# A decoder layer: last projection slot by token halves, two best by counted comparisons, first gather by halves

## What was changed

The last slot runs all products of the first half, then those of the second, with the router product of block 2 and the first half's transposes in between; the residual add and the copies into newT go by half. The choice compares each logit with the other three of its row (160 elements for 10 rows), masks the upper triangle, and counts wins and losses. The matmul for the largest count gets a bank of its own behind the ranks. TensorE gets three products whose results nobody reads (keep_busy). The first gather accumulates half by half, and the expert weights move behind the first xeT. The `window` constant starts at 1.

```diff
-            new_xT(3)
+            for h in range(HALF):
+                add_out(1, 3, (h,))
+                last_xT(h)
...
-            step(TR(best1, le, AX.X, ALU.max), TR(g_best, lg, AX.X, ALU.max))
-            step(TT(hit, le, per_group(best1), ALU.is_equal), TT(g_hit, lg, per_half(g_best), ALU.is_equal))
...
-            step(TT(hot1, hot1, hot2, ALU.add))
-            TT(wide_mask, hot1, per_group(g_hot), ALU.mult).then_inc(small_dve, 1)
...
+            step(TT(wins, rows_of(logits).unsqueeze(3).to_broadcast([P, ROWS, EG, EG]),
+                    rows_of(logits).unsqueeze(2).to_broadcast([P, ROWS, EG, EG]), ALU.is_ge))
+            step(TT(wins, wins, of("upper").rearrange("p (a b) -> p a b", a=EG).unsqueeze(1).to_broadcast(
+                [P, ROWS, EG, EG]), ALU.mult))
+            step(TR(rows_of(won), wins, AX.X, ALU.add),
+                 TR(rows_of(lost), wins.rearrange("p r a b -> p r b a"), AX.X, ALU.add))
+            step(TT(lost, lost, won, ALU.subtract))
+            step(TT(hot_by_half, lost.rearrange("p (h n) -> p h n", h=HALF),
+                    of("limit").unsqueeze(1).to_broadcast([P, HALF, NG + NE]), ALU.is_lt))
+            TT(wide_mask, hot_e, per_group(g_hot), ALU.mult).then_inc(small_dve, 1)
...
-            own(nc.vector.tensor_scalar(pos[:, :, 0:NE], pos[:, :, 0:NE], -1.0, None, ALU.add))
...
+                    if half_ready is not None and half == 0:
+                        last.then_inc(half_ready, 1)
...
+                    if first and c == 0:
+                        weights()
...
+            def keep_busy(n):
+
+                nc.tensor.matmul(bank[3][:, 0:n], ident, small[:, 0:n], start=True, stop=True)
+
+            def last_slot(dst):
+
+                first = 2 * (SLOTS_OUT - 1)
+                for half in range(HALF):
+                    for part in range(2):
+                        pe.wait_ge(halves_split, 2 * SLOTS_QKV * HEAD_GROUPS + first + part + 1)
+                        for kk in range(2):
+                            k = KD - 4 + 2 * part + kk
+                            last = split_product(bank[dst + half][:, :], (oT_hi, oT_lo), (w_hi, w_lo), k,
...
+                        if half == 1 and part == 0:
+                            new_xT(3, (0,))
+                    if half == 0:
+                        last.then_inc(last_half_full, 1)
+                        route(2)
+                last.then_inc(halves_used, 2)
...
-            route(2)
-            new_xT(3)
+            new_xT(3, (1,))
             route(3).then_inc(parts_ready, 1)
             pe.wait_ge(parts_moved, 1)
             add_quarters(bank[5], hid, NG + NE).then_inc(routed_pe, 1)
+            for _ in range(2):
+                keep_busy(512)
...
-            nc.tensor.matmul(bank[1][:, NE:3 * NE], ones, masks, start=False, stop=False, skip_group_check=True)
-            nc.tensor.matmul(bank[1][:, 2 * NE:3 * NE], ones, mask[:, 0, :], start=False, stop=True,
+            nc.tensor.matmul(bank[1][:, NE:2 * NE], ones, mask[:, 0, :], start=False, stop=True,
                              skip_group_check=True).then_inc(routed_pe, 1)
+            for half in range(HALF):
+                last = nc.tensor.matmul(bank[2][:, 0:NE], ones, mask[:, half, :], start=half == 0, stop=half == 1)
+            last.then_inc(routed_pe, 1)
+            keep_busy(384)
...
+                def first_gather():
+
+                    for half in range(HALF):
+                        pe.wait_ge((pickD_half, pickD_ready)[half], 1)
+                        for k in range(4):
+                            last = nc.tensor.matmul(bank[GATHER_BANKS[0]][:, k * P:(k + 1) * P],
+                                                    x_rows(half, k), pickD[:, half, :], start=(half == 0 and k == 0),
+                                                    stop=(half == HALF - 1 and k == 3), skip_group_check=True)
+                    last.then_inc(g_full, 1)
```

More of the change, by code:

```diff
@@ L76 @@
 for _name, _n in (("gT", 3 * KD), ("relT", HEADS), ("onehot", 384), ("ident", P), ("tri", P), ("ones", P),
-                  ("strict", P), ("window", CAP), ("ramp", 4), ("steps", 4), ("wf", KD * FOX + 24),
+                  ("strict", P), ("window", CAP), ("upper", 16), ("limit", NG + NE), ("steps", 4), ("wf", KD * FOX + 24),
                   ("wr", KD * (NG + NE) + 12), ("bf", HALF * FOX), ("rb", HALF * (NG + NE)), ("add4", NG + NE)):
@@ L104, in small_table @@
     put("add4", r[:, None] % QUAD == np.arange(NG + NE)[None, :])
-    put("window", np.tile(np.arange(CAP), (P, 1)))
-    put("ramp", np.tile([4, 3, 2, 1], (P, 1)))
+    put("window", np.tile(1 + np.arange(CAP), (P, 1)))
+    put("upper", np.tile(np.triu(np.ones((4, 4)), 1).reshape(1, -1), (P, 1)))
+    put("limit", np.tile(np.arange(4)[None, :] - np.array([2, 1, 1, 1, 1])[:, None], (P, 1, 1)))
     put("steps", np.tile([CAP, 2 * CAP, 3 * CAP], (P, 1)))
@@ L220, in layer @@
         tri_ones = small[:, COLS["tri"].start:COLS["ones"].stop]
-        window, ramp, gT = of("window"), of("ramp"), of("gT")
+        window, gT = of("window"), of("gT")
         wf, wr = of("wf"), of("wr")
@@ L289, in layer @@
         xt_full = sem("xt_full")
+        last_half_full, pickD_half = sem("last_half_full"), sem("pickD_half")
         xt_moved_act, xt_moved_dve = sem("xt_moved_act"), sem("xt_moved_dve")
@@ L316, in layer @@
         LAST_BANKS = (0, 1, 6, 7)
-        XT_BANK = {0: 4, 1: 6, 2: 6, 3: 0}
+        XT_BANK = {0: 4, 1: 6, 2: 6}
+        LAST_XT_BANK = (0, 6)
         OUT_BANKS = {(0, 0): 0, (0, 1): 2, (0, 2): 0, (0, 3): 2, (1, 0): 4, (1, 1): 6, (1, 2): 0, (1, 3): 2}
@@ L586, in _, with new_x @@
                     period(h, s, True)
-            def new_x(cb):
-                for h in range(HALF):
+            def new_x(cb, halves=range(HALF)):
+                for h in halves:
                     act.wait_ge(x_added, 2 * cb + h + 1)
@@ L594, in new_x, with last_xT @@
                                          accum_out=ssq[:, 2 + 4 * h + cb:3 + 4 * h + cb]).then_inc(squares, 1)
+            def last_xT(h):
+                act.wait_ge(xt_full, 6 + 2 * h + 1)
+                nc.scalar.activation(newT[:, 12:14, h * P:(h + 1) * P],
+                                     tokens_of(bank[LAST_XT_BANK[h]][:, :])[:, :, h * P:(h + 1) * P],
+                                     ACT.Copy).then_inc(xt_moved_act, 1)
             def new_xT(cb):
@@ L617, in _ @@
             new_xT(2)
-            new_x(3)
-            new_xT(3)
+            for h in range(HALF):
+                new_x(3, (h,))
+                last_xT(h)
             root(4)
@@ L854, in _, with add_out @@
                     period(h, s, True)
-            def add_out(kind, cb):
+            def add_out(kind, cb, halves=range(HALF)):
                 i = OUT_ORDER.index((kind, cb, 2 * kind + 1))
-                dve.wait_ge(halves_used, 2 * (SLOTS_IN + i + 1))
-                for h in range(HALF):
+                if halves[0] == 0 and i == SLOTS_OUT - 1:
+                    dve.wait_ge(last_half_full, 1)
+                else:
+                    dve.wait_ge(halves_used, 2 * (SLOTS_IN + i + 1))
+                for h in halves:
                     to, of_x, product = x_old(h, cb), x_old(h, cb), bank[OUT_BANKS[kind, cb] + h][:, :]
@@ L898, in _, with last_xT @@
                     new_xT(2)
-                if i in (9, 11, 13, 15):
+                if i in (9, 11, 13):
                     add_out(1, (i - 9) // 2)
-            new_xT(3)
+            def last_xT(h):
+                dve.wait_ge(xt_full, 6 + 2 * h + 2)
+                nc.vector.tensor_copy(newT[:, 14:16, h * P:(h + 1) * P],
+                                      tokens_of(bank[LAST_XT_BANK[h] + 1][:, :])[:, :, h * P:(h + 1) * P]).then_inc(
+                                          xt_moved_dve, 1)
+            for h in range(HALF):
+                add_out(1, 3, (h,))
+                last_xT(h)
             dve.wait_ge(squares, HALF + 8)
@@ L914, in _ @@
             TT, TR = nc.vector.tensor_tensor, nc.vector.tensor_reduce
+            ROWS = HALF * (1 + NG)
             ALL4 = [P, HALF, NG, EG]
@@ L925, in per_group, with rows_of @@
                 return v.unsqueeze(3).to_broadcast(ALL4)
[L927 to L934, removed]
+            def rows_of(v):
+                return v.rearrange("p (r e) -> p r e", e=EG)
+            flat = rt[:, :, :].rearrange("p h n -> p (h n)")
+            wins = flat[:, 0:16 * ROWS].rearrange("p (r a b) -> p r a b", a=EG, b=EG)
+            logits, lost, won, hot = (flat[:, 160 + 40 * n:200 + 40 * n] for n in range(4))
+            best, sums = flat[:, 0:ROWS], flat[:, 16:16 + ROWS]
+            over = less[:, :, :].rearrange("p h n -> p (h n)")
+            exp_e = by_group(less[:, :, 4:20])
+            hot_by_half = hot.rearrange("p (h n) -> p h n", h=HALF)
+            hot_e, g_hot = by_group(hot_by_half[:, :, NG:]), hot_by_half[:, :, 0:NG]
+            sums_by_half = sums.rearrange("p (h r) -> p h r", h=HALF)
```

(81 more changed lines are left out.)

## The program it belongs to

```python
x = x + jnp.concatenate([fo, mo], axis=-1) @ w_out[l]
h = rmsnorm(x, ffn_norm_g[l])
g_logits = (t @ w_group_router) + b_group_router
group = jnp.argmax(g_logits, axis=-1)
e_logits = jnp.einsum('td,dge->tge', t, w_expert_router) + b_expert_router   # of the group chosen
p_exp = jax.nn.softmax(e_logits, axis=-1)
top_p, top_i = lax.top_k(p_exp, EXPERT_TOPK)
top_p = top_p / jnp.sum(top_p, axis=-1, keepdims=True)
...
hid = jax.nn.silu(jnp.einsum('td,edf->tef', t, w_gate)) * jnp.einsum('td,edf->tef', t, w_up)
y = jnp.einsum('tef,efd->td', hid * combine[:, :, None], w_down)
```

## Where the time went without the edit

| what | us |
|---|---|
| median of 3 runs | 901.77 (901.22 to 902.71) |
| the profiled execution | 900.66 |
| its span in the trace | 898.9 |
| TensorE busy | 848.8 (94%) |
| VectorE busy | 363.8 (40%) |
| ScalarE busy | 257.0 (29%) |

### Profiler output for the unedited kernel

How to read it: one execution, slowest core, us unless ns; L and a number is a source line. 1 busy time by engine, 2 the same in 40 slices (tenths; PEclk the granted TensorE clock), 3 DMA queues, 4 the chain that set the end, 5 groups by cost and what they waited for, 6 DMA issues and landing times.

```text
span 898.9 us, 11251 instructions
## 1 busy us (share of the span) xinstructions
PE 848.8 (94%) x4130; PEld 528.0 (59%) x4130; DVE 363.8 (40%) x624; ACT 257.0 (29%) x400; POOL 40.8 (5%) x42
## 2 busy tenths in 40 slices
PE   6999999999999999995999999999999999989993
PEld 4788888888888888873435344353443533535431
DVE  6364664555565476645112313022221231231306
ACT  6564554554564364532004010010100101001004
POOL 1102130021002000000000000000000000000000
PEclk9999999999999999997999999999999999999997
DMA  9986656547546677764999999999999999999962
GB/s 333 385 278 187 203 174 217 179 140 240 178 143 188 228 285 280 281 231 191 337 418 388 363 424 418 419 422 419 422 421 420 421 421 421 423 419 422 422 262 94
DMA packets 67647, 281.25 MB, mean 313 GB/s; under 512 B 4736, under 2 KB 4896, under 8 KB 44960
## 3 DMA queue, kind: packets, MB, share of 16 engines
q1 hardware_dynamic: 66400, 276.61, 79.6%
q0 software_dynamic: 1216, 4.24, 1.6%
HBM read 278.69 MB, written 2.14 MB: 312 GB/s over the span
## 4 chain that ended last, share of the span: by engine, by line
PE 91%; DVE 4%; issue 1%; ACT 1%; DMA 1%; DVEq 0%; SPq 0%; ACTq 0%
PE bank L1342 25%; PE bank L1095 13%; PE bank L1097 13%; PE bank L1096 13%; PE bank L1372 12%; PE bank L1319 7%; PE bank L1297 2%; DVE y_sum L1025 2%; PE bank L1144 1%; PE bank L1298 1%; PE bank L1176 1%; PE bank L1153 1%; DMA ring<-in_w_in 1%; DVE hid L1032 1%; PE bank L1362 1%
## 5 line engine op out<-in xcount | busy, mean ns | idle before, releaser
L741 DVE TENSOR_TENSOR w_lo<-ring,w_hi 128x1024 fp32r<-128x1024 f32 x128 | 164.0, 1286 | 117.5 <-ACT w_hi L499 117.1
L499 ACT ACTIVATE w_hi<-ring 128x1024 fp32r<-128x1024 f32 x128 | 133.7, 1058 | 116.9 <-PE bank L1097 107.4
L1095 PE MATMUL bank<-w_hi,hT_hi 128*128 128x512 f32 x384 | 153.3, 399 | 5.4 <-DVE w_lo L741 5.4
L1097 PE MATMUL bank<-w_hi,hT_lo 128*128 128x512 f32 x384 | 150.5, 392 | 0.0
L1096 PE MATMUL bank<-w_lo,hT_hi 128*128 128x512 f32 x384 | 150.5, 392 | 0.0
L1095 PEld LDWEIGHTS bank<-w_hi,hT_hi 128*128 128x128 f32 x384 | 72.7, 189 | 21.5 <-issue 7.1
L1342 PE MATMUL bank<-ring,xeT 128*64 128x512 f32 x384 | 85.1, 595 | 0.0
L1097 PEld LDWEIGHTS bank<-w_hi,hT_lo 128*128 128x128 f32 x384 | 72.6, 189 | 15.6
L1096 PEld LDWEIGHTS bank<-w_lo,hT_hi 128*128 128x128 f32 x384 | 72.8, 189 | 14.6
L1319 PEld LDWEIGHTS bank<-pickD,x 128*128 128x128 f32 x512 | 60.6, 196 | 20.4 <-issue 18.7
L1319 PE MATMUL bank<-pickD,x 128*128 128x128 f32 x512 | 65.2, 284 | 1.7 <-DVE pickD L988 1.7
(11 more groups left out here) (186 smaller groups left out, 807.5 us busy)
## 6 DMA issues: line engine op xcount, KB each, us to landing
ring<-in_w_in SPq DMA_DIRECT2D x47, 1024.0 KB, 5.2
ring<-in_w_gate SPq DMA_DIRECT2D x26, 1024.0 KB, 13.3
ring<-in_w_up SPq DMA_DIRECT2D x22, 1024.0 KB, 16.8
extra<-in_w_up SPq DMA_DIRECT2D x20, 1024.0 KB, 14.8
ring<-in_w_out SPq DMA_DIRECT2D x16, 1024.0 KB, 5.2
early_a<-in_w_gate SPq DMA_DIRECT2D x16, 1024.0 KB, 12.9
early_a<-in_w_up SPq DMA_DIRECT2D x16, 1024.0 KB, 18.6
ring<-in_w_down SPq DMA_DIRECT2D x16, 1024.0 KB, 16.1
```

What stands on the lines that cost most here:

```text
L499: nc.scalar.activation(w_hi[:, n % SPLITS, :], ring[:, at, cols], ACT.Copy).then_inc(halves_hi, 1)
L741: ins = nc.vector.tensor_tensor(w_lo[:, n % SPLITS, :], ring[:, at, cols], w_hi[:, n % SPLITS, :].bitcast(F32), ALU.subtract)
L1095: nc.tensor.matmul(dst, hi, rhs_of(rhs[0]), start=first, stop=False)
L1097: return nc.tensor.matmul(dst, lo, rhs_of(rhs[0]), start=False, stop=last)
```

## Measured

About level: a run takes 0.49% less time than it did.

| what | before | after |
|---|---|---|
| median, us | 901.22 (899.78 to 902.71) | 897.63 (896.03 to 899.1) |
| ratio | | 0.9951, 95% interval 0.9939 to 0.9963 |
| the profiled execution, us | 900.66 | 897.79 |
| its span, us | 898.9 | 896.0 |

A forecast was written before the change was run, and what follows sets the result against it. One chain of waits from the output projection's last product to the first gathered tokens was taken to bound the kernel. Gains of 0.4 + 1.1 + 0.8 + 0.3 + 2.0 = 4.6 us gave 897.2 us, range 895.4 to 899.8.

The forecast's parts named there:

- The expert stage follows the chain one to one: Behind the first gate product: DMA engines wait for buffers TensorE frees, so the end should gain what the chain gains.
- the expert weights moved to VectorE: On VectorE behind the first xeT: they should hide beside a 3.65 us gate product.
- The slot by halves: Last projection slot: residual adds no longer in one row, router product and transposes take most back; gain 0.4 us.
- The choice: Selection to the mask's end, 3.33 us before: four large steps of 0.4 us, together about 2.2; gain 1.1 us.
- The ranks: Behind the mask: three matmuls become two and two small VectorE steps before pickD go; gain 0.8 us.
- The gather's earlier start: First gather may begin after half of pickD, 0.5 us earlier, but extra product and filler stand ahead; gain 0.3 us.
- The clock: TensorE at full clock if the fillers hold it: 1.7 us on the gather, 0.3 on the ranks, 2.0 in all.
- some 2: Case that the clock falls all the same: fillers run at half speed ahead of the gather, some 2 us left, 900.
- the fillers are what holds the clock: Condition of the 2.0 us clock term: TensorE fell to half once idle, and fillers would keep it up.
- The way to end slower: Clock at half through fillers, gather and first gate product, which costs some 3.6 us more: 904 us; slower 0.04.
- The lower end of the range: Selection: if its large steps are cheap, the kernel takes 895.5 us.

## Looking back

### Why the prediction was right, and where its steps missed

The prediction said 4.6 us faster, 897.2 us; measured were 897.63 us and a ratio of 0.9951, which is 4.4 us. The main cause of the outcome is a shorter chain of waits between the output projection and the first gate product, together with TensorE's clock on it: in the profiled executions the way from block 2's transposes (just ahead of the last projection slot) to the first gate product fell from 23.79 to 19.11 us. Of these 4.68 us, about 2.0 are the clock, which stayed at 1.00 instead of falling to 0.50: a gather in one piece took 2.07 us at full clock and 3.69 at half, and the ranks save some 0.4 us. 1.25 are the choice by counting, 0.8 the dropped rank product and VectorE steps, 0.4 the gather by halves, 0.15 the slot by halves.

That the total came so close is in part luck. The profiled span ended only 2.9 us earlier, and over three profiled executions of each kernel the spans are 3.1 us apart on average; the two medians differ by 3.6. The clock held in the chain in two of three executions, a loss of 1.7 us later on was in no term, and some executions of the kernel before were slower than the one the prediction was read from (902.92 us against 900.66).

- The expert stage follows the chain one to one, so that the end gains what the chain gains. Right for the first four pairs, whose hid (VectorE's product ahead of the down projection) came 4.6 us earlier each, and the expert weights moved to VectorE do hide: from the first gate product to the first hid 34.44 us pass before and after. It missed at the end: in the profiled execution the clock fell once more in the fourth pair, 0.9 us into its down product, and took 1.7 us back (59.88 us between two pairs' hid instead of 58.19).
- The slot by halves, counted at 0.4 us. It is 0.15: with the slot put back whole the way to the logits was 12.35 us against 12.20. The second half's add ends 0.1 us later than before, as the router product and the transposes now lie in the slot, and smaller copies give a little more than that back.
- The choice, counted at 1.1 us. It is 1.25: the four steps on 160 elements took 1.42 us together, where the estimate had 1.6. The Trainium skill's page "VectorE: DVE Perf Modes" (the section on the TRN2 errata) has (N + 151)/0.96 ns for a float32 add of two tensors; worked out for 160 elements that is an estimate of 324 ns. The trace agrees: its compare and its multiply of 160 elements took 0.32 and 0.33 us.
- The ranks, counted at 0.8 us apart from the clock. Right: the way from the mask to pickD is 1.21 us shorter, and some 0.4 of it are the clock, which leaves 0.8.
- The gather's earlier start, counted at 0.3 us: 0.1, as the filler of 384 columns (the last of the three products whose results nobody reads) ends at 415.34, just before pickD is whole at 415.40. The gather by halves is still worth some 0.4 us to the gather's end, since at full clock it takes 1.80 us where one in one piece took 2.07.
- The clock, counted at 2.0 us if the fillers hold it, taken as one yes or no for the kernel. The size is right where the clock held; what missed is the one yes or no. Nor does the fall wait until TensorE stands idle in the choice, as the prediction had it: in one execution of the kernel before it came at 409.8 us, while the last router product ended only at 410.87. In two of three profiled executions of the changed kernel it held; in one it fell 1.1 us before the first filler began, and the chain took 22.80 us. Only 1.0 us against the kernel before was left then, where the prediction had "some 2": at half speed two fillers take 3.59 us and the ranks wait a microsecond for them.
- That the fillers are what holds the clock: half right. Without them the ratio was 0.9981 (0.9970 to 0.9993), but put into the kernel before on their own they gave 0.9991 (0.9977 to 1.0005). That kernel waits longer for the mask and pickD, and the clock fell twice. By these ratios neither the fillers nor the shorter chain makes the gain alone; 1.7 and 0.8 us are less than the 4.4 of both. Yet in the profile without fillers the clock fell at 409.3 us, before a filler would have run, so how the fillers hold it is not shown.
- The way to end slower, a clock low into the first gate product, did happen, but in an execution of the kernel before (60.77 us to the first hid instead of 58.2) and without the fillers. It made the kernel before slower, and so the gain larger. The gate product then took 5.77 and 5.36 us instead of 3.65, some 2 us more and not 3.6, as the clock came back within it.
- The lower end of the range, 895.5 us if the large steps of the choice are cheap, does not come out of the prediction's own terms: the four were put at 1.6 us together, and even at the 0.20 us of a step on 32 elements they would give back only 0.8 us, which is 896.4.

Open: why the clock falls ahead of the fillers in some executions. With the waits ahead of them filled as well it held in the profiled execution (ratio 0.9941, 0.9921 to 0.9962), which fits idle time there but is not told apart from chance. Open too is whether the later fall among the pairs, in two of three executions of the changed kernel and in none of three of the kernel before, is chance.

### What to carry to other kernels

Where a chain of small steps leaves TensorE waiting, read the granted clock behind it: a gather in one piece took 2.07 us at full clock and 3.69 at half, 1.6 us more, and no single step saved on VectorE was worth that. A filler does not always hold the clock: in two executions with fillers the clock fell before the first one ran, in one as it began and in one 0.3 us into it. If the clock falls all the same, the filler runs at half speed too and delays the work behind it (by 1.0 us here). Profile such a kernel more than once: one execution showed 19.11 us, another 22.80 for the same program. And read on to the end of the span: of the 4.68 us gained in the chain the profiled execution kept 2.9.

### What the runs showed of the hardware that was not expected

The clock does not fall at a fixed place of a program: in the kernel before at about 411.1 and 409.8 us, in the changed one at 409.2 or not at all on this way. The Trainium skill's page "TensorE: Matmul & The Clock Gate" (What's actually happening) says that the same kernel shows different numbers of slow matmuls from run to run, by where its start happens to fall. The lengths of 19.1 and 22.8 us agree that one program varies; no run here shows that its start is the reason.

Nor had TensorE stood idle long just ahead of the fall. In the kernel before it ended the last router product at 410.81 and the clock fell some 0.3 us later; in the stretch before that TensorE was busy for 1.26 of 2.0 us and the clock was 1.00:

```profile
409.00:411.00 2.00, 1.26 (x12) 0.70 (x12) 1.31 (x7) 1.49 (x2) 0.00 (x0) 1.00 1.03 430
```

In the fourth pair of the changed kernel the clock fell after two waits of 0.83 and 0.86 us around a 0.67 us transpose, with the down product already running, in a stage in which TensorE is otherwise busy nearly throughout, and it cost 1.7 us; the other pairs have the same waits and kept it.
